# Opening of a two-layer attention trunk on eight cores: where each tile's inverse root is made, where the norm's row is read, and in which order the value pieces run

## The chip, the cores and the metric

One Trainium2 chip, all 8 cores, each with its own copy of the program. The metric is the device time of the slowest core in microseconds. TensorE is called PE, VectorE DVE, ScalarE ACT, GpSimd POOL, and SyncE, which only issues DMAs here, SP.

## The reference

Two layers over 1024 rows of width 1024. Each layer is

- `h = x / sqrt(mean(x*x) + 1e-6) * norm_g` (a root for each row, a gain for each column);
- `proj = h @ w_in`, cut into queries, keys, values and output gates of branch A (8 heads, chunked attention over 9 chunks of 64 with a clipped relative-position bias) and of branch B (8 query and 2 key heads, rotary positions, a window of 128, a sink), and two gates for the merge;
- each branch's output times `silu(z)`, through its own projection, times the sigmoid of its gate; the sum through `w_out`, added to `x`.

At the end stands one more rmsnorm with `final_g`. The rotary tables are the sine and cosine of position times frequency.

## The kernel before

Each core computes its own tile of 128 output rows and everything that tile depends on: layer 0 for tiles 0 to 7 of its window (keys and values) and 3 to 7 (queries and gates), layer 1 for tiles 3 to 7 and, from the scores on, tile 7 alone. The order of all work is written out by hand, engine by engine; semaphores tie the five programs together, and an engine that waits holds back everything that stands behind the wait in its own program.

Products keep float32 accuracy by splitting both sides into a high and a low part and adding three matmuls (high by high, high by low, low by high; `mm3`, L891 to L894). So each weight block of 128x1024 is split: the high copy by ACT or POOL (L1228, L787), the low part by POOL or DVE (L793, L1518).

The opening of layer 0 goes over the tiles in the order `HT[0]`, that is 3, 4, 5, 6, 7, 0, 1, 2 (here called turns 0 to 7). For each turn:

1. ACT sums the squares of the row (`squares`, L1215).
2. The root: DVE reduces and scales the sum (L1487, L1489), ACT takes the square root (`root`, L1222), DVE takes the reciprocal and makes one Newton step (L1496, L1491 to L1494, L1497). `ROOTS` lets turns 3 and 4 share one such chain, and turns 5, 6 and 7 another.
3. DVE scales the tile: `over_rms` (L1505) multiplies x, the root and the gain row `norm_row`. That row was spread over the partitions by a matmul (L1135) and copied from PSUM to SBUF by ACT (L1383).
4. PE transposes the tile in eight 128x128 blocks into two banks of PSUM (`h_transposes`, L905).
5. ACT copies the high part out (`h_hi`, L1233), DVE the low part (`h_lo`, L1511).
6. PE makes the value piece of that tile: 24 matmuls of 256 columns into a third bank (`piece`; for turn 0 `first_piece`, L1120 to L1127). `piece` waits for the tile's low part before its first matmul. ACT and DVE evacuate the piece (L1248, L1526).

PE's program here is: transposes 0 and 1, first piece, transposes 2, piece 1, transposes 3, piece 2, and so on to piece 7, then the key pieces of head pair 0 (three, with 384, 320 and 320 columns), its two query pieces, the first seven chunks of the next key piece, and the first scores (L979). `bank(n)` gives a piece one of three banks in turn, `bank_free(n)` waits until the piece three before it has been evacuated.

Beside it: DVE writes the bias rows (L1477, L1479) at turn 5; SP then writes them to DRAM, expands them there and, when that has ended, loads them per head; POOL adds corner masks and the padding row (`with_pad`, L825), which the first scores' maxima need. The loads of weight blocks 4 and 5 wait for the last value piece. POOL splits blocks 2 and 3 only once six tiles are scaled. The 17 angle steps of the rotary tables (`angle_step`, L1443) stand on DVE behind the last value piece; the two sines on ACT behind them, with a table load on either side, and ACT's copies of the first key pieces behind that.

In layer 1 the same chain (one root per tile) stands between the last five output products; POOL splits weight blocks `LATE0` to `NW + 3` and two more there.

## Time and profile before

| | us |
|---|---|
| median of the 2 runs shown | 792.44 |
| lowest, highest | 755.33, 829.55 |
| the profiled execution | 756.05 |
| span of its slowest core (6) | 754.3 |
| spans of cores 0 to 3 | 744.5 to 748.6 |
| spans of cores 4 to 7 | 751.3 to 754.3 |
| PE, DVE, ACT, POOL busy in core 6's span | 97%, 50%, 37%, 47% |

The profiled execution took 756.05 us, 1.75 us more than the span of its slowest core, which is what lies around the instructions. All times below are on core 6, counted from the start of its span. The granted clock is TensorE's, as a share of 2.4 GHz: mean 0.979 to 0.981 on cores 4 to 7 and 0.990 to 0.994 on cores 0 to 3. A busy matmul is not a matmul at its peak, so the gap between PE's rows, and what ended it, says more than its busy share.

### The profile page before, as it was taken

The numbers are of one execution on the slowest core, as the hardware profiler recorded it, in microseconds if no ns is written. First come the engines' busy times: TensorE is split into PE (matmuls) and PEld (weight loads), VectorE is DVE, ScalarE is ACT, GpSimd is POOL, SyncE is SP. The second block draws the span as 40 slices with busy tenths as digits, with TensorE's granted clock in tenths as the row PEclk, the third lists the DMA queues.
The fourth block names the chain that finished last, engine by engine and source line by source line (L and its number), as shares of the span: only waits on it lengthen the run. The fifth ranks groups of instructions, "written<-read, shape, count | busy, mean of one in ns | idle before, by whom it ended". The sixth has DMA issues, their size and how long they took to land.

```text
span 754.3 us, 12425 instructions; the slowest of 8 cores (744.5 to 754.3 us)
## 1 busy us (share of the span) xinstructions
PE 734.7 (97%) x4794; PEld 698.1 (93%) x4794; DVE 377.2 (50%) x935; ACT 282.5 (37%) x679; POOL 355.0 (47%) x311
## 2 busy tenths in 40 slices
PE   7999999999999999999999999999999999999996
PEld 5898999999999999999999999998888899989885
DVE  5874776666888877678111111012155325563322
ACT  6525675565555555444011010112212324343202
POOL 2316876655868358687445541740881025231000
PEclk9999999999999999999999999999899999999999
DMA  8324315302121141112222210416424044586850
GB/s 243 123 82 128 125 48 127 105 29 66 54 70 55 43 141 56 57 58 61 80 84 58 83 57 29 140 56 189 156 102 146 1 148 157 194 287 226 268 204 29
DMA packets 26076, 82.32 MB, mean 109 GB/s; under 512 B 3969, under 2 KB 4737, under 8 KB 26018
## 3 DMA queue, kind: packets, MB, share of 16 engines
q1 hardware_dynamic: 26018, 81.52, 33.8%
q8 instruction: 39, 0.64, 0.3%
q14 instruction: 19, 0.16, 0.1%
HBM read 79.76 MB, written 5.82 MB: 113 GB/s over the span
## 4 chain that ended last, share of the span: by engine, by line
PE 82%; DVE 8%; issue 3%; ACT 3%; DMA 2%; SPq 1%; POOL 0%; DVEq 0%; ACTq 0%; POOLq 0%
PE acc L892 20%; PE acc L894 20%; PE acc L893 20%; PE acc L937 6%; PE acc L1017 2%; PE acc L1004 2%; DMA xt<-x 2%; PE acc L1196 2%; PE acc L1185 2%; PE acc L979 1%; PE acc L980 1%; DVE pt L1636 1%; PE acc L992 1%; DVE xt L1505 1%; DVE s L1608 1%
## 5 line engine op out<-in xcount | busy, mean ns | idle before, releaser
L892 PE MATMUL acc<-hTb,w_hi 128*128 128x320 f32 x576 | 180.5, 313 | 1.0 <-DVE k L1533 1.0
L894 PE MATMUL acc<-hTb,w_lo 128*128 128x320 f32 x576 | 179.6, 312 | 0.0
L893 PE MATMUL acc<-hTb,w_hi 128*128 128x320 f32 x576 | 179.6, 312 | 0.0
L793 POOL TENSOR_TENSOR w_lo<-w_raw,w_hi 128x1024 fp32r<-128x1024 f32 x60 | 148.1, 2468 | 15.4 <-ACT w_hi L1228 11.1
L787 POOL TENSOR_SCALAR w_hi<-w_raw 128x1024 fp32r<-128x1024 f32 x52 | 57.8, 1112 | 150.5 <-DMA w_raw<-weights 134.2
L892 PEld LDWEIGHTS acc<-hTb,w_hi 128*128 128x128 f32 x576 | 110.0, 191 | 1.3 <-issue 1.3
L893 PEld LDWEIGHTS acc<-hTb,w_hi 128*128 128x128 f32 x576 | 110.1, 191 | 0.0
L894 PEld LDWEIGHTS acc<-hTb,w_lo 128*128 128x128 f32 x576 | 110.0, 191 | 0.0
L892 PE MATMUL acc<-w_hi,hTb 128*128 128x256 f32 (+1 forms) x248 | 75.9, 306 | 0.4
L825 POOL TENSOR_TENSOR bm<-bias,pad_f 128x640 f32<-128x640 f32 (+1 forms) x48 | 74.0, 1543 | 0.9
L894 PE MATMUL acc<-w_hi,hTb 128*128 128x256 f32 (+1 forms) x248 | 74.5, 300 | 0.0
L893 PE MATMUL acc<-w_lo,hTb 128*128 128x256 f32 (+1 forms) x248 | 74.4, 300 | 0.0
L841 POOL TENSOR_SCALAR s<-s,small 128x640 f32<-128x640 f32 (+1 forms) x48 | 37.6, 784 | 77.5 <-DVE small L1624 77.3
L1317 ACT ACTIVATE s<-s,small 128x640 f32<-128x640 f32 (+1 forms) x48 | 39.0, 812 | 62.2 <-DVE small L1608 61.9
L1636 DVE TENSOR_TENSOR pt<-acc,pt 128x384 fp32r<-128x384 f32 (+2 forms) x88 | 41.0, 504 | 35.3 <-ACT pt L1334 35.1
L1740 DVE SCALAR_TENSOR_TENSOR merged<-gate,acc 128x640 f32<-128x640 f32 x8 | 6.6, 822 | 103.6 <-PE acc L894 103.6
L892 PEld LDWEIGHTS acc<-w_hi,hTb 128*128 128x128 f32 x248 | 47.3, 191 | 2.4 <-issue 1.0
L894 PEld LDWEIGHTS acc<-w_hi,hTb 128*128 128x128 f32 x248 | 47.3, 191 | 1.6
L893 PEld LDWEIGHTS acc<-w_lo,hTb 128*128 128x128 f32 x248 | 47.3, 191 | 1.4
L1334 ACT ACTIVATE pt<-acc 128x384 fp32r<-128x384 f32 (+2 forms) x88 | 35.4, 450 | 35.0 <-PE acc L1004 34.7
L1403 ACT ACTIVATE gate<-acc 128x640 f32<-128x640 f32 x16 | 11.3, 704 | 80.9 <-PE acc L894 80.9
L937 PE MATMUL acc<-w_raw,h 128*128 128x256 f32 x176 | 41.1, 388 | 0.0
(218 smaller groups left out, 1558.2 us busy)
## 6 DMA issues: line engine op xcount, KB each, us to landing
w_raw<-weights SPq DMA_DIRECT2D x94, 512.0 KB, 4.8
wy_raw<-weights SPq DMA_DIRECT2D x12, 512.0 KB, 6.5
bias<-bias_dram SPq DMA_DIRECT2D x16, 320.0 KB, 4.1
xt<-x SPq DMA_DIRECT2D x8, 512.0 KB, 12.1
wo_raw<-weights SPq DMA_DIRECT2D x6, 512.0 KB, 8.7
bias_dram<-ext_dram SPq DMA_DIRECT2D x1, 2560.0 KB
xr<-x SPq DMA_DIRECT2D x5, 512.0 KB, 10.8
wx_raw<-weights SPq DMA_DIRECT2D x4, 512.0 KB, 9.4
```

The lines of the kernel that those rows point to most:

```text
L787: pool.tensor_scalar(hi, raw, 1.0, 1.0, ALU.mult, ALU.mult).then_inc(hi_pool, 1)
L793: pool.tensor_tensor(lo, raw, hi.bitcast(F32), ALU.subtract).then_inc(lo_pool, 1)
L825: pool.tensor_tensor(bm_of(t)[:, 0:w], bias[head(t) % BIAS_BUFS][:, SW - w:SW], pad_f[:, k0:k0 + w], ALU.add).then_inc(bm_done, 1)
L841: pool.tensor_scalar(s, s, rinv[:, i, 0:1], 1.0, ALU.mult, ALU.mult).then_inc(pr_done, 1)
L892: pe.matmul(dst, stat[0], mov[0], start=first, stop=False)
L893: pe.matmul(dst, stat[0], mov[1], start=False, stop=False)
L894: return pe.matmul(dst, stat[1], mov[0], start=False, stop=last)
L937: mm = pe.matmul(bank(n)[:, 0:256], h7[:, k, :], whole_pair(x.blocks[0], k), start=k == 0, stop=k == KC - 1)
L1004: mm = pe.transpose(tr_bank(g)[:, j * P:j * P + P], s_of(t)[:, a:a + P], ident[:, :])
L1317: act.activation(s, s, ACT.Exp, bias=nmax[:, i, 0:1], scale=-1.0, accum_out=esum[:, i, 0:1]).then_inc(ex_done, 1)
L1334: act.activation(dst, src, copy).then_inc(ph_done, 1)
L1636: dve.tensor_tensor(lo, src, hi.bitcast(F32), ALU.subtract).then_inc(pl_done, 1)
```

## The change

- Root: ACT's squares are scaled by 1/32 before squaring, so that the accumulated sum is the mean. POOL adds epsilon (for layer 1 also the second half's sum) and raises the result to the power -0.5. DVE's and ACT's steps of the chain go, except for the last norm. Each tile has its own root; none is shared.
- Gain row of layer 0: `over_rms` reads it from PSUM (banks 4 and 5); ACT's copy of it goes. For that, value pieces use banks 6 and 7 alone, each waits for the piece two before it, and the first key piece waits for the last value piece's evacuation.
- Value pieces 1 to 7: for each, the 16 matmuls on the tile's high part come first, then the 8 on its low part; the wait for the low part moves between them.
- Orders: ACT copies the high part of turn 0 ahead of the two weight blocks. DVE does its low parts of turns 0 and 1 ahead of the scalings of turns 2 and 3, the bias rows at turn 4, and 13 of the 17 angle steps between turns 5, 6 and 7. POOL splits block 2 between the roots of turns 6 and 7 and block 3 behind it, and waits for the padding row after that. SP issues the frequencies and positions ahead of the last tile, and the padding row behind it.
- Layer 1: POOL makes the roots, one behind each of the splits of blocks `NW` to `NW + 3`, and one more.
- ACT's warm-up loads the table of Sin instead of Sqrt, and ahead of layer 1's squares that of Exp; the later load of Exp there goes.

```diff
-ROOTS = [(0, [3], 1), (0, [4], 2), (0, [5], 3), (0, [6, 7], 5), (0, [0, 1, 2], 8),
-         (1, [3], 14), (1, [4], 15), (1, [5], 16), (1, [6], 17), (1, [7], 18), (2, [7], 22)]
-ROOT1 = 5
+ROOT1, ROOT2 = len(HT[0]), len(HT[0]) + len(HT[1])
...
+        ROOT_OF_D = D ** -0.5
+        minus_half = small[:, 274:275]
+        gain_psum = acc[:, 4:6, :]
...
         def bank(n):
-            return acc[:, 5 + n % 3, :]
+            return acc[:, 6 + n % 2 if n < len(HT[0]) else 5 + n % 3, :]
...
             load(3)
-            sp.dma_start(pad_f[:, :], pad.to_broadcast([P, SEQ])).then_inc(pad_in, 16)
-            load_x(0, HT[0][7])
             sp.dma_start(freq[:, :], rope_freq.to_broadcast([P, HALF])).then_inc(rope_in, 16)
             with nc.allow_non_contiguous_dma(reason="a few KB"):
                 sp.dma_start(pos_i[:, :], positions.rearrange("(m p) -> p m", p=P)).then_inc(rope_in, 16)
+            load_x(0, HT[0][7])
+            sp.dma_start(pad_f[:, :], pad.to_broadcast([P, SEQ])).then_inc(pad_in, 16)
...
+                step(pool.memset(minus_half, -0.5))
...
+            def inverse_root(l, i):
+                t = HT[l][i]
+                mean, y = ssq[:, l, t:t + 1], rstd[:, l, t:t + 1]
+                if l == 0:
+                    pool.wait_ge(sq_done, i + 1)
+                    pool.tensor_scalar(mean, part_sq[:, l, t, 0:1], EPS, 1.0, ALU.add, ALU.mult).then_inc(root_sum, 1)
+                else:
+                    pool.wait_ge(sq_done, len(HT[0]) + len(HT[1]) + i + 1)
+                    pool.tensor_scalar(mean, part_sq[:, l, t, 0:1], part_sq[:, l, t, 1:2], EPS, ALU.add, ALU.add).then_inc(root_sum, 1)
+                pool.wait_ge(root_sum, HT0[l] + i + 1)
+                pool.tensor_tensor(y, mean, minus_half, ALU.pow).then_inc(rt_done, 1)
...
             masks()
+            inverse_root(0, 0)
+            inverse_root(0, 1)
             split_lo(1)
+            for i in range(2, 7):
+                inverse_root(0, i)
+            split(2)
+            inverse_root(0, 7)
+            split(3)
             pool.wait_ge(pad_in, 16)
-            pool.wait_ge(xs_done, 6)
-            split(2)
-            split(3)
             for n in range(4, EARLY):
...
             steps(0)
-            for n in range(LATE0, NW + 4):
+            for n in range(LATE0, NW):
                 split(n)
+            for i in range(len(HT[1])):
+                if i < 4:
+                    split(NW + i)
+                inverse_root(1, i)
...
             def bank_free(n):
-                x, m = PIECES[n], n - 3
+                x, m, first = PIECES[n], n - 3, len(HT[0])
+                if n == first + 1:
+                    pe.wait_ge(xs_done, first)
+                    return
+                if n <= first + 2:
+                    m = {first: first - 1, first + 2: first - 2}.get(n, n - 2)
...
+            def value_piece(n):
+                x = PIECES[n]
+                i = HT[0].index(x.tiles[0])
+                bank_free(n)
+                dst, rows = bank(n)[:, 0:2 * P], h_rows(x.tiles[0])
+                pe.wait_ge(ht_hi, i + 1)
+                for k in range(KC):
+                    hi, lo = w_side(x.blocks[0], 2, k)
+                    pe.matmul(dst, rows[0][:, k, :], hi, start=k == 0, stop=False)
+                    pe.matmul(dst, rows[0][:, k, :], lo, start=False, stop=False)
+                pe.wait_ge(ht_lo, i + 1)
+                for k in range(KC):
+                    mm = pe.matmul(dst, rows[1][:, k, :], w_side(x.blocks[0], 2, k)[0], start=False, stop=k == KC - 1)
+                mm.then_inc(pj_done, 1)
...
             for i in range(1, len(HT[0])):
-                piece(V_FIRST[0][i], 0, KC)
+                value_piece(V_FIRST[0][i])
...
-                act.activation(junk[l][:, n_squares[0] % 2, 0:cols], x_tile(min(l, 1), t)[:, c0:c0 + cols], ACT.Square,
+                act.activation(junk[l][:, n_squares[0] % 2, 0:cols], x_tile(min(l, 1), t)[:, c0:c0 + cols], ACT.Square, scale=ROOT_OF_D,
                                accum_out=part_sq[:, l, t, part:part + 1]).then_inc(sq_done, 1)
...
-            act.activation(warm[:, 1:2], warm[:, 0:1], ACT.Sqrt)
-            for step, i in (("sq", 0), ("root", 0), ("gain", 0), ("sq", 1), ("root", 1), ("w", 0), ("w", 1), ("hi", 0), ("sq", 2),
-                            ("root", 2), ("hi", 1), ("v", 0), ("sq", 3), ("sq", 4), ("root", 3), ("hi", 2), ("sq", 5),
-                            ("v", 1), ("sq", 6), ("hi", 3), ("sq", 7), ("root", 4), ("v", 2), ("hi", 4), ("v", 3),
-                            ("hi", 5), ("v", 4), ("hi", 6), ("v", 5), ("hi", 7), ("v", 6), ("v", 7)):
+            act.activation(warm[:, 1:2], warm[:, 0:1], ACT.Sin)
+            for step, i in (("sq", 0), ("sq", 1), ("hi", 0), ("w", 0), ("w", 1), ("hi", 1), ("sq", 2), ("sq", 3), ("sq", 4),
+                            ("v", 0), ("hi", 2), ("sq", 5), ("v", 1), ("sq", 6), ("hi", 3), ("v", 2), ("hi", 4), ("sq", 7),
+                            ("v", 3), ("hi", 5), ("v", 4), ("hi", 6), ("v", 5), ("hi", 7), ("v", 6), ("v", 7)):
...
-                elif step == "gain":
-                    act.wait_ge(gain_ps, 1)
-                    act.activation(norm_row[0][:, :], acc[:, 5:7, :].rearrange("p b c -> p (b c)"), copy).then_inc(gain_set, 1)
...
-                if f >= 5:
-                    root(ROOT1 + f - 5)
...
-                    dve.wait_ge(xs_done, len(HT[0]))
...
             def over_rms(l, i):
                 t = HT[l][i]
                 dst = xs7[:, :] if l == 1 and t == QT[1][0] else x_tile(l, t)
-                dve.scalar_tensor_tensor(out=dst, in0=x_tile(l, t), scalar=rstd[:, l, t:t + 1], in1=norm_row[l][:, :],
-                                         op0=ALU.mult, op1=ALU.mult).then_inc(xs_done, 1)
+                dve.wait_ge(rt_done, HT0[l] + i + 1)
+                if l == 0:
+                    dve.scalar_tensor_tensor(out=halves(dst), in0=halves(x_tile(l, t)), scalar=rstd[:, l, t:t + 1],
+                                             in1=gain_psum, op0=ALU.mult, op1=ALU.mult).then_inc(xs_done, 1)
+                else:
+                    dve.scalar_tensor_tensor(out=dst, in0=x_tile(l, t), scalar=rstd[:, l, t:t + 1], in1=norm_row[:, :],
...
-            inverse_root(0)
-            dve.wait_ge(gain_set, 1)
+            dve.wait_ge(gain_ps, 1)
             over_rms(0, 0)
-            inverse_root(1)
             over_rms(0, 1)
             split_lo(0)
-            split_lo(1)
             h_lo(0, 0)
-            for i in (2,):
-                inverse_root(i)
-                over_rms(0, i)
             h_lo(0, 1)
+            over_rms(0, 2)
+            over_rms(0, 3)
             evac_lo(V_FIRST[0][0])
-            inverse_root(3)
-            over_rms(0, 3)
             for i in range(2, len(HT[0])):
                 h_lo(0, i)
-                if i == 3:
-                    inverse_root(4)
-                evac_lo(V_FIRST[0][i - 1])
                 if i + 2 < len(HT[0]):
                     over_rms(0, i + 2)
-                if i == 5:
+                if i == 4:
                     bias_rows()
+                evac_lo(V_FIRST[0][i - 1])
+                for a in {5: range(2), 6: range(2, 8), 7: range(8, 13)}.get(i, ()):
+                    wait(dve, tab, a)
+                    angle_step(a)
             evac_lo(V_FIRST[0][-1])
+            for a in range(13, TAB_STEPS):
+                wait(dve, tab, a)
+                angle_step(a)
...
-            for i in range(TAB_STEPS):
-                wait(dve, tab, i)
-                angle_step(i)
...
-                inverse_root(ROOT1 + i)
                 over_rms(1, i)
```

## Rows read from the trace of the kernel before

**Rows 1.** The page: busy time by engine, then the chain that ended last.
```profile
PE 734.7 (97%) x4794; PEld 698.1 (93%) x4794; DVE 377.2 (50%) x935; ACT 282.5 (37%) x679; POOL 355.0 (47%) x311
...
PE 82%; DVE 8%; issue 3%; ACT 3%; DMA 2%; SPq 1%; POOL 0%; DVEq 0%; ACTq 0%; POOLq 0%
```
**Rows 2.** Busy us by stretch: PE, weight load, DVE, ACT, POOL; clock, DMA share, GB/s.
```profile
100.00:337.00 237.00, 235.02 (x1811) 234.03 (x1810) 174.42 (x508) 134.34 (x365) 157.52 (x165) 1.00 0.24 72
```
**Rows 3.** Timeline of PE to 72 us: start, us, line, shapes, [idle before <-releaser].
```profile
9.29 1.97 PE L905 MATMUL acc<-ident,xt 128*128 128x128 f32 x8
...
18.87 1.09 PE L905 MATMUL acc<-ident,xt 128*128 128x128 f32 x8 [1.72 <-DVE xt L1505]
...
24.38 0.36 PE L892 MATMUL acc<-w_hi,hTb 128*128 128x256 f32 x1
...
28.12 0.36 PE L892 MATMUL acc<-w_hi,hTb 128*128 128x256 f32 x1
...
42.50 0.36 PE L892 MATMUL acc<-w_hi,hTa 128*128 128x256 f32 x1 [0.66 <-DVE hTa L1511]
...
48.33 0.34 PE L892 MATMUL acc<-hTa,w_hi 128*128 128x384 f32 x1
...
60.73 0.39 PE L892 MATMUL acc<-hTb,w_hi 128*128 128x320 f32 x1 [1.04 <-DVE k L1533]
...
71.98 0.41 PE L979 MATMUL acc<-k,q 128*128 128x384 f32 x1 [0.33 <-DVE q L1541]
```
**Rows 4.** Timeline of ACT: the second weight copy, and squares of tiles 5 and 2.
```profile
11.68 1.06 ACT L1228 ACTIVATE w_hi<-w_raw 128x1024 fp32r<-128x1024 f32 x1 [1.01 <-DMA w_raw<-weights]
14.79 1.06 ACT L1215 ACTIVATE junk<-xt 128x1024 f32<-128x1024 f32 x1 [1.13 <-DMA xt<-x]
15.75 0.19 ACT L1215 ACTIVATION_READ_ACCUMULATOR junk<-xt 128x1 f32 x1
...
27.00 1.06 ACT L1215 ACTIVATE junk<-xt 128x1024 f32<-128x1024 f32 x1 [1.44 <-DMA xt<-x]
```
**Rows 5.** Timeline of DVE: a scaling and the low part behind it.
```profile
17.52 1.28 DVE L1505 SCALAR_TENSOR_TENSOR xt<-xt,small,norm_row 128x1024 f32<-128x1024 f32 x1
18.73 1.22 DVE L1511 TENSOR_TENSOR hTb<-acc,hTb 128x1024 fp32r<-128x1024 f32 x1
```
**Rows 6.** Timeline of POOL and DVE, two pairs that run beside each other.
```profile
12.90 2.46 POOL L793 TENSOR_TENSOR w_lo<-w_raw,w_hi 128x1024 fp32r<-128x1024 f32 x1 [10.23 <-ACT w_hi L1228]
13.69 1.23 DVE L1511 TENSOR_TENSOR hTb<-acc,hTb 128x1024 fp32r<-128x1024 f32 x1 [0.57 <-ACT hTb L1233]
...
32.74 2.40 POOL L793 TENSOR_TENSOR w_lo<-w_raw,w_hi 128x1024 fp32r<-128x1024 f32 x1
32.83 3.40 DVE L1505 SCALAR_TENSOR_TENSOR xt<-xt,small,norm_row 128x1024 f32<-128x1024 f32 x1
```
**Rows 7.** Groups of POOL with shapes kept apart: count, busy us, mean ns, idle before.
```profile
L787 POOL TENSOR_SCALAR w_hi<-w_raw 128x1024 fp32r<-128x1024 f32 x52 | 57.8, 1112 | 150.5 <-DMA w_raw<-weights 134.2 <-DVE xt L1505 16.3
...
L834 POOL COPY s<-small 128x2 f32<-128x2 f32 x24 | 5.1, 212 | 6.7 <-PE acc L1007 3.8 <-PE acc L1004 3.0
```
**Rows 8.** Timeline of ACT and DVE: table load, last value piece's evacuation, four angle steps.
```profile
48.93 1.28 ACT L1391 ACT_TABLE_LOAD   x1
...
48.95 0.42 DVE L1526 TENSOR_TENSOR v_st<-acc,v_st 128x256 fp32r<-128x256 f32 x1 [2.46 <-ACT v_st L1248]
...
51.32 1.80 DVE L1460 SCALAR_TENSOR_TENSOR ang<-turns,ang 128x256 f32<-128x256 f32 x4
```
**Rows 9.** Timeline of DVE and POOL: the bias rows, and the first masked biases.
```profile
40.88 0.34 DVE L1479 TENSOR_SCALAR ext<-table 16x384 f32<-16x384 f32 x1
...
68.58 2.82 POOL L825 TENSOR_TENSOR bm<-bias,pad_f 128x512 f32<-128x512 f32 x2
```
**Rows 10.** Timeline of DVE and PE: a scaling and the first transposes of layer 1.
```profile
552.30 1.61 DVE L1505 SCALAR_TENSOR_TENSOR xr<-xr,small,norm_row 128x1024 f32<-128x1024 f32 x1
...
560.79 1.04 PE L905 MATMUL acc<-ident,xr 128*128 128x128 f32 x8
```

More of the change, by code:

```diff
@@ L1134, in _ @@
             for h in range(2):
-                mm = pe.matmul(acc[:, 5 + h, :], ones[0:1, :].bitcast(F32), gain_0[:, 512 * h:512 * h + 512], start=True, stop=True)
+                mm = pe.matmul(gain_psum[:, h, :], ones[0:1, :].bitcast(F32), gain_0[:, 512 * h:512 * h + 512], start=True, stop=True)
             mm.then_inc(gain_ps, 1)
@@ L1214, in squares, with last_root @@
                 n_squares[0] += 1
-                act.activation(junk[l][:, n_squares[0] % 2, 0:cols], x_tile(min(l, 1), t)[:, c0:c0 + cols], ACT.Square,
+                act.activation(junk[l][:, n_squares[0] % 2, 0:cols], x_tile(min(l, 1), t)[:, c0:c0 + cols], ACT.Square, scale=ROOT_OF_D,
                                accum_out=part_sq[:, l, t, part:part + 1]).then_inc(sq_done, 1)
-            def root(i):
-                l, tiles, _ = ROOTS[i]
-                at_ = slice(tiles[0], tiles[-1] + 1)
-                act.wait_ge(ms_done, i + 1)
-                act.activation(rms[:, l, at_], ssq[:, l, at_], ACT.Sqrt).then_inc(rt_done, 1)
+            def last_root():
+                act.wait_ge(ms_done, 1)
+                act.activation(rms[:, DEPTH, ST - 1:ST], ssq[:, DEPTH, ST - 1:ST], ACT.Sqrt).then_inc(rt_done, 1)
             def split_hi(n):
@@ L1405, in _ @@
                 act.activation(mg[0][0][:, i, :], merged[i % 2][:, :], copy, scale=0.5).then_inc(mg_h, 1)
-            act.activation(warm[:, 1:2], warm[:, 0:1], ACT.Sqrt)
+            act.activation(warm[:, 1:2], warm[:, 0:1], ACT.Exp)
             for f, (c, tiles) in enumerate(O_UNITS[0]):
@@ L1422, in _ @@
                     h_hi(1, 3 + i)
-                if i == 1:
-                    act.activation(warm[:, 1:2], warm[:, 0:1], ACT.Exp)
             steps(1)
@@ L1434, in _ @@
                 squares(2, QT[1][0], 256 * c, 256, c)
-            root(ROOT1 + 5)
+            last_root()
         @block.vector
         def _(dve):
-            n_roots = [0]
             a0, a1 = ang[:, 0, :], ang[:, 1, :]
@@ new lines, in last_inverse_root @@
+            def last_inverse_root():
+                at_ = slice(ST - 1, ST)
+                ms, y, t = ssq[:, DEPTH, at_], rstd[:, DEPTH, at_], rsq[:, DEPTH, at_]
+                dve.wait_ge(sq_done, len(HT[0]) + len(O_UNITS[0]) + len(O_UNITS[1]))
+                dve.tensor_reduce(ms, part_sq[:, DEPTH, at_, :], mybir.AxisListType.X, ALU.add).then_inc(ms_in, 1)
+                dve.wait_ge(ms_in, 1)
+                dve.tensor_scalar(ms, ms, EPS, None, ALU.add).then_inc(ms_done, 1)
+                dve.wait_ge(rt_done, ROOT2 + 1)
+                dve.reciprocal(y, rms[:, DEPTH, at_]).then_inc(rs_done, 1)
+                dve.wait_ge(rs_done, 1)
+                dve.tensor_scalar(t, y, y, ms, ALU.mult, ALU.mult).then_inc(rs_done, 1)
+                dve.wait_ge(rs_done, 2)
+                dve.tensor_scalar(t, t, -0.5, 1.5, ALU.mult, ALU.add).then_inc(rs_done, 1)
+                dve.wait_ge(rs_done, 3)
+                dve.tensor_scalar(y, y, t, None, ALU.mult).then_inc(rs_done, 1)
+                dve.wait_ge(rs_done, 4)
```

38 lines of the change are left out of this document (9 added, 29 removed).

## The prediction

> **What bounds the kernel now.** First the page: PE is busy for 97% of the span and carries 82% of the chain that ended last [rows 1]. So an edit pays only where PE stands still. Second, busy time by stretch: from 100 to 337 us PE is busy for 235.02 of 237.00 us [rows 2], so time is to be found ahead of that. Third, PE's own timeline to the first scores [rows 3], where the brackets say what ended each stand. What matters is the pace: between the first matmuls of value pieces 2 and 3, with nothing to wait for, lie 28.12 - 24.38 = 3.74 us (one piece and one set of transposes). From transposes 2 (18.87) piece 1 would start 0.8 us later (the pace of 3.74 less a piece's 2.9) and piece 6 five paces on, at 38.4. It starts at 42.50, so 4.1 us are lost there. Pieces 6 and 7 then run closed up to the key pieces: 48.33 - 42.50 = 5.83 us. A last stand of 1.04 us follows at 60.73, ahead of the query pieces; the first scores start at 71.98.
>
> What makes those 4.1 us: piece 1 waits for the low part of its tile, which DVE makes only behind the scaling of the next one (18.73 + 1.22 [rows 5]); the last square waits for its tile until 27.00 [rows 4] and three roots wait for it together; and one scaling takes 3.40 us instead of 1.28 because POOL's low part of a weight block runs beside it for 2.40 us [rows 5, 6].
>
> **Change, part by part.**
>
> *The root.* The squares of turn 2 end at 15.94 [rows 4], its scaling starts at 17.52 [rows 5]: 1.58 us for seven small instructions on two engines. Now POOL runs two, with three hand-overs. No row shows a power on POOL. Below, the nearest row is its small copy, 0.21 us [rows 7]; above, its longest instruction, two inputs of 128x1024, 2.46 us [rows 6]. An operand of one column is nearest to the small copy; I take 0.4 us for the power, as it is more than a copy, 0.2 for the sum and some 0.1 a hand-over: 0.9 us, so 0.7 less than now for turn 0 (transposes 0 at 8.6 instead of 9.29).
>
> *ACT's order.* Transposes 0 take 1.97 us [rows 3], so the high copy of turn 0 runs from 10.6 to 11.6 and pushes the two weight copies of 1.06 us each [rows 4] to 13.7; the second now ends at 12.74. POOL's low part of that block, 2.46 us [rows 6], then ends at 16.25 and not at 15.36. The root of turn 2 stands behind it on POOL: its data is there at 15.94, it starts at 16.25 and gives 17.1. Transposes 2 follow the scaling as now, 1.35 us after its start, at 18.45: 0.4 us gained. The first piece ends near 17.4, covered.
>
> *Low parts last, and DVE's order.* The low parts of turns 0 and 1 now go ahead of the scalings of turns 2 and 3. Piece 1 no longer waits; it starts at 18.45 + 0.8 = 19.25; now it can't before 18.73 + 1.22 = 19.95 [rows 5].
>
> *Gain row from PSUM.* DVE's cost stays near 1.28 us. The low part reads PSUM and SBUF and takes 1.23 us in the midst of POOL's 2.46, while the scaling with two SBUF operands takes 3.40 beside POOL's 2.40 [rows 6]. So I take it that the new scalings are not held up, and the two stands they caused go. ACT's copy of the row (hidden now) goes too.
>
> *Roots of their own, last tile earlier on SP's queue.* Walking ACT, DVE and POOL forward at the durations above, the scalings of turns 3 to 7 end near 19.3, 22.5, 27.7, 30.1 and 34. PE asks for them at 22.2, 25.9, 29.7, 33.4 and 37.1. The tightest margin is 2 us. The square that waited until 27.00 has 8 us of slack, so whether positions, now ahead of it in the queue, delay it by a microsecond decides nothing. POOL's splits of blocks 2 and 3 (1.1 + 2.4 us each) end near 33, ten us before use; the padding row behind them is needed only at the biases. So PE keeps its pace from piece 1: piece 6 at 19.25 + 5 x 3.74 = 37.95, **4.55 us earlier** than 42.50, key pieces due at 43.8.
>
> *The bank of the first key piece.* It is the last value piece's. PE now stands until ACT and DVE have evacuated it: in the rows that ends at 48.95 + 0.42 = 49.37 [rows 8], 1.04 us behind the moment at which PE went on (48.33). **+1.04 us**, new. The 13 early angle steps stand on DVE in waits it has anyway; each is of the kind of the four that take 1.80 us together [rows 8]; the last five of them (2 us) end with the last value piece and could add a few tenths.
>
> *Angles earlier.* Four steps are left behind the last evacuation (44.85): 1.8 us, then two sines (like the 0.42 us of an evacuation of as many columns) and a table load of 1.28 us [rows 8]: ACT is free near 49. PE asks for the first key piece's bank only after all three, which take 60.73 - 1.04 - 48.33 = 11.36 us: at 56.2. The stand of 1.04 us at 60.73 goes: **-1.04 us**. Should Square need another table set than Sin, each load falls in idle time of ACT, ahead of the first tile or ahead of the sines: nothing.
>
> *Bias rows a turn earlier.* They end at 41.2 now, and the first masked bias at 70.0 (half of a pair of 2.82) [rows 9], 28.8 us later. Now near 31 + 28.8 = 60, where the first scores want it at 67.4. Covered.
>
> *Layer 1.* The first scaling ends at 552.30 + 1.61 = 553.9, its transposes run at 560.79 without a stand [rows 10]: 6.9 us of slack. POOL's roots stand between splits there, so a scaling can be held for one split of 3.5 us. Two more splits and the first corner masks slip behind the last root, beside the value pieces of that layer and ahead of the key pieces and scores that use them. Nothing, in both directions. The removed ACT and DVE steps are idle-engine time: nothing.
>
> **Sum** against the profiled execution: 756.05 - 4.55 + 1.04 - 1.04 = 751.5 us. That execution lies close to the lower of the two runs shown (755.33); their median, 792.44, is half way to a run of 829.55, and I forecast runs like the lower one. Behind the first scores PE is the bound, so the gain should carry to the end.
>
> **Where the skill speaks against it.** POOL's first low part of a weight block took 2.46 us, the next 2.40 [rows 6]: no surcharge on a first use. The Trainium skill, GPSIMD Engine Reference, "Instruction dispatch", says that the first call to a freshly loaded kernel also pays an instruction fetch of some 6 us. If the power were such a call, the sum by the page would be some 757.
>
> **Rivals.**
> - *A first use costs d.* Turn 0's root delays transposes 0, through them the weight copies, POOL's low part and the root of turn 2: everything moves by d, less up to 0.9 us that transposes 0 save if they no longer fall in the slow start. It uses up the gain at d = 5.4. Against: the first low part's row. 752 to 757; 0.08.
> - *The power is slow each time (p up to 2.46).* It counts twice ahead of piece 1, for turn 0 and for turn 2: 751.5 + 2(p - 0.4), at most 755.6. 0.15.
> - *Slower: POOL's roots become the pace.* Place: turns 2 to 7, one after the other. From p + 0.5 over 3.74 us POOL sets the pace; the gain is gone at p = 2.7, and at p = 5 the root of turn 7 (with block 2's split of 3.5 us ahead of it) comes at about 56, the key pieces at 63 instead of 48.3: near 770.5; past 771 from 5.1. Against: the one row of few columns, 0.21 us [rows 7]. 0.05.
> - *The lock stays.* The scalings of turns 5 to 7 are held by POOL's splits, which now run from 24.5 to 33 in their midst: 2.1 us each, less the margins of some 2: 753 to 754. Against: the pair at 13 us [rows 6]. 0.05.
> - *The gain is handed back behind the first scores*, in the first nine steps, which hang on hand-overs between engines and on loads. For: that PE is the bound is read only from 100 us on [rows 2]. Against: all that these steps wait for moves with PE. 753.5 to 756; 0.12.
> - *More is saved* (power of 0.2 us, shorter first transposes): 750; 0.05.
>
> **Numbers.** The forecast, a gain of 3.5 to 5.5 us, has 0.50. Range 747.5 to 757: down to a gain of 8.5 us, past the 4.1 + 1.04 us of stands and the 0.9 of slow transposes, with the spread between executions; up to the first-use case. It leaves out some 0.15. A measurement of this kernel can tell about 2% (15 us) from no change. Faster by that would take more than all of PE's missing time here: 0.02. Slower by it: 0.04, the slow power and mishaps like it. Within: 0.94.
>
> **What would show it.** Right: transposes 2 at 18.2 to 18.7; pieces 1 to 6 at 3.74 us with no stand; scalings all near 1.28 us; a stand of 1 us at the first key piece near 44 and none ahead of the query pieces; first scores at 67 to 68; after that the same distances as before. Wrong: a power over 1 us on POOL; scalings over 2 us beside POOL's splits; the last value piece evacuated late because angle steps are ahead of it; the first scores waiting for the biases; a stand ahead of layer 1's transposes.

## The result and the profile after

The changed kernel took **752.29 us** (median of 11 runs) against 755.81 us (median of 10 runs of the kernel before, taken beside it). The ratio is **0.9955, 95% interval 0.9944 to 0.9965**: 3.4 us less, with an interval of 2.6 to 4.2 us: faster by more than nothing, and by much less than 2%. The profiled execution took 751.24 us, with a span of 749.1 us on its slowest core, now core 4; that is 4.8 us below the profiled execution before. In some executions the cores of one die run at a lower granted clock and take longer; these are left out of every ratio here, and where they left too few an experiment has no ratio. Core 0, on which the experiments are read, has a granted clock of 1.00 up to 70 us in every one of them.

The page of the changed kernel (of core 4, where [rows 1] are of core 6), busy time by engine and the shares of the chain that ended last:

```profile
PE 733.1 (98%) x4794; PEld 698.5 (93%) x4794; DVE 366.1 (49%) x873; ACT 276.1 (37%) x664; POOL 366.8 (49%) x338
...
PE 90%; DVE 5%; ACT 3%; issue 2%; POOL 1%; DVEq 0%; POOLq 0%; ACTq 0%
```

Beside [rows 1]: DVE has 62 instructions fewer and POOL 12 us more of work, and PE's share of the chain has gone from 82% to 90%. A stand is a time in which PE waits; this is what removed stands look like.

PE's timeline on core 6, the core of [rows 3] (start, us, line, shapes, and in brackets the stand and what ended it):

```profile
6.65 2.50 PE L1153 MATMUL acc<-ident 128*128 128x128 f32 x10
9.25 1.80 PE L929 MATMUL acc<-ident,xt 128*128 128x128 f32 x8
...
18.87 1.09 PE L929 MATMUL acc<-ident,xt 128*128 128x128 f32 x8 [0.95 <-DVE xt L1535]
...
19.72 0.36 PE L986 MATMUL acc<-w_hi,hTb 128*128 128x256 f32 x1
...
23.47 0.36 PE L986 MATMUL acc<-w_hi,hTb 128*128 128x256 f32 x1
...
38.45 0.36 PE L986 MATMUL acc<-w_hi,hTa 128*128 128x256 f32 x1
...
45.46 0.41 PE L916 MATMUL acc<-hTa,w_hi 128*128 128x384 f32 x1 [1.03 <-DVE v_st L1559]
...
56.75 0.31 PE L916 MATMUL acc<-hTb,w_hi 128*128 128x320 f32 x1
...
68.33 0.41 PE L1024 MATMUL acc<-k,q 128*128 128x384 f32 x1
```

Between the first matmuls of value pieces 1 and 6 (19.72 and 38.45) lie five paces and not one stand: 18.73 us, where before it was 22.4. The transposes of turn 2 start at 18.87, exactly as before. The stand of 1 us ahead of the first key piece (45.46) is new, the one ahead of the query pieces (56.75) is gone. The first scores start 3.65 us earlier than on this core before; on the mean of the eight cores 67.96 instead of 71.73, **3.77 us** earlier. That is the gain; it is all made ahead of the first scores. Piece 6 itself starts 4.05 us earlier on core 6. The cores have also drawn together: piece 6 starts between 41.22 and 43.58 before, and between 37.78 and 38.45 after.

POOL's timeline, same core. The power is L842, the sum with epsilon L837, a weight block's low part L795:

```profile
6.96 0.19 POOL L837 TENSOR_SCALAR small<-small 128x1 f32<-128x1 f32 x1 [4.13 <-ACT junk L1260]
7.24 0.56 POOL L842 TENSOR_TENSOR small<-small 128x1 f32<-128x1 f32 x1
...
14.08 2.51 POOL L795 TENSOR_TENSOR w_lo<-w_raw,w_hi 128x1024 fp32r<-128x1024 f32 x1 [3.52 <-ACT w_hi L1271]
16.68 0.19 POOL L837 TENSOR_SCALAR small<-small 128x1 f32<-128x1 f32 x1
16.95 0.55 POOL L842 TENSOR_TENSOR small<-small 128x1 f32<-128x1 f32 x1
...
26.32 2.40 POOL L795 TENSOR_TENSOR w_lo<-w_raw,w_hi 128x1024 fp32r<-128x1024 f32 x1
...
31.58 2.41 POOL L795 TENSOR_TENSOR w_lo<-w_raw,w_hi 128x1024 fp32r<-128x1024 f32 x1
```

ACT's timeline, same core: the end of the first square, the two weight copies, the end of the square of turn 2:

```profile
6.59 0.19 ACT L1260 ACTIVATION_READ_ACCUMULATOR junk<-xt 128x1 f32 x1
...
12.01 2.00 ACT L1271 ACTIVATE w_hi<-w_raw 128x1024 fp32r<-128x1024 f32 x2
...
15.76 0.20 ACT L1260 ACTIVATION_READ_ACCUMULATOR junk<-xt 128x1 f32 x1
```

DVE's timeline, same core: scalings (L1535), the second bias row (L1510) and the last value piece's evacuation (L1559):

```profile
7.92 1.28 DVE L1535 SCALAR_TENSOR_TENSOR xt<-xt,small,acc 128x1024 f32<-128x1024 f32 x1 [7.92 <-POOL small L842]
...
17.54 2.47 DVE L1535 SCALAR_TENSOR_TENSOR xt<-xt,small,acc 128x1024 f32<-128x1024 f32 x2 [0.95 <-POOL small L842]
...
26.39 1.27 DVE L1535 SCALAR_TENSOR_TENSOR xt<-xt,small,acc 128x1024 f32<-128x1024 f32 x1
...
31.63 2.57 DVE L1510 TENSOR_SCALAR ext<-table 16x384 f32<-16x384 f32 x1
...
44.89 0.43 DVE L1559 TENSOR_TENSOR v_st<-acc,v_st 128x256 fp32r<-128x256 f32 x1
```

Three readings. The scaling at 26.39 takes 1.27 us in the midst of POOL's low part at 26.32; before, such a pair took 3.40 [rows 6]. The root of turn 2 (16.68) starts right behind POOL's low part, which ended at 16.59, though ACT had its square ready at 15.96. And the bias row, which the change has moved beside POOL's low part at 31.58, takes 2.57 us instead of 0.34 [rows 9].

### The profile page after: what moved, and what is told of

Same layout as the page of the kernel before. It is cut to its first block, busy times and chain, and to the rows that moved or that the text cites. A ratio compares the mean times of both kernels' runs of the same rounds, so it can differ in the third digit from the quotient of the medians.

```text
span 749.1 us, 12367 instructions; the slowest of 8 cores (741.1 to 749.1 us)
## 1 busy us (share of the span) xinstructions
PE 733.1 (98%) x4794; PEld 698.5 (93%) x4794; DVE 366.1 (49%) x873; ACT 276.1 (37%) x664; POOL 366.8 (49%) x338
## 4 chain that ended last, share of the span: by engine, by line
PE 90%; DVE 5%; ACT 3%; issue 2%; POOL 1%; DVEq 0%; POOLq 0%; ACTq 0%
PE acc L916 21%; PE acc L917 20%; PE acc L918 20%; PE acc L966 8%; PE acc L1062 3%; PE acc L1049 3%; PE acc L1241 2%; PE acc L1230 2%; PE acc L1024 2%; PE acc L929 2%; PE acc L1025 2%; PE acc L1037 1%; DVE pt L1669 1%; PE acc L990 1%; PE acc L987 1%
## 5 line engine op out<-in xcount | busy, mean ns | idle before, releaser
L795 POOL TENSOR_TENSOR w_lo<-w_raw,w_hi 128x1024 fp32r<-128x1024 f32 x60 | 150.4, 2506 | 9.3 <-ACT w_hi L1271 5.0
L916 PE MATMUL acc<-w_hi,hTb 128*128 128x256 f32 (+1 forms) x216 | 66.6, 308 | 0.0
L918 PE MATMUL acc<-w_hi,hTb 128*128 128x256 f32 (+1 forms) x216 | 65.5, 303 | 0.0
L917 PE MATMUL acc<-w_lo,hTb 128*128 128x256 f32 (+1 forms) x216 | 65.4, 303 | 0.0
L918 PEld LDWEIGHTS acc<-w_hi,hTb 128*128 128x128 f32 x216 | 41.2, 191 | 1.6
L917 PEld LDWEIGHTS acc<-w_lo,hTb 128*128 128x128 f32 x216 | 41.3, 191 | 1.4
L916 PEld LDWEIGHTS acc<-w_hi,hTb 128*128 128x128 f32 x216 | 41.2, 191 | 1.4
```

What stands on the lines that cost most here:

```text
L795: pool.tensor_tensor(lo, raw, hi.bitcast(F32), ALU.subtract).then_inc(lo_pool, 1)
L916: pe.matmul(dst, stat[0], mov[0], start=first, stop=False)
L917: pe.matmul(dst, stat[0], mov[1], start=False, stop=False)
L918: return pe.matmul(dst, stat[1], mov[0], start=False, stop=last)
```

## Experiments

All distances and starts are read on core 0 unless said otherwise. In the changed kernel core 0 has its transposes of turn 2 at 18.62, piece 6 at 38.19, the first key piece at 45.20 and the first scores at 67.65. Three groups of four kernels ran on three chips, each group beside its own runs of the kernel before (some 746.6, 754.4 and 745.9 us). So times compare only within a group; distances on PE compare across them. All ratios are to the kernel before, not to the changed kernel.

### The bank of the last value piece

```diff
-            return acc[:, 6 + n % 2 if n < len(HT[0]) else 5 + n % 3, :]
+            return acc[:, 7 - n % 2 if n < len(HT[0]) else 5 + n % 3, :]
...
-                    m = {first: first - 1, first + 2: first - 2}.get(n, n - 2)
+                    m = {first: first - 2, first + 2: first - 1}.get(n, n - 2)
```

> The changed kernel with the two banks of the value pieces swapped: the last value piece lies in bank 6, the one before it in bank 7, which is the first key piece's. Theory: in the changed kernel PE stands ahead of the first key piece only because that bank's last user is the piece just ended; on core 0 last value piece to key piece takes 4.06 us (45.20 - 41.14) where PE needs 2.9. Swapped, it takes 2.9, the key and query pieces and the first scores move 1.1 to 1.2 us forward (first scores at 66.5 on core 0 instead of 67.65) and the kernel gains 1.1 us, about 751.2 where the changed kernel has 752.3. Rival: the stand is the angle steps' (five of them lie ahead of the evacuation on DVE), or the sines then come too late for the first key piece's evacuation and a stand of up to 1.1 us returns ahead of the query pieces: no gain.

Measured: ratio to the kernel before 0.9924 (0.9904 to 0.9944). The first key piece starts 2.88 us behind the seventh value piece instead of 4.06, and the first scores at 66.45. PE's timeline, and its only wait from 20 to 75 us (us in total, times, the longest):

```profile
44.07 0.34 PE L916 MATMUL acc<-hTa,w_hi 128*128 128x384 f32 x1
...
PE acc L1024 <- DVE q L1574: 0.3, 1, 0.3
```

So the new stand is the bank that the first key piece shares with the last value piece. It is worth 1.2 us, and no stand comes up behind it.

### The order of the high part and the weight copies

```diff
-            for step, i in (("sq", 0), ("sq", 1), ("hi", 0), ("w", 0), ("w", 1), ("hi", 1),
+            for step, i in (("sq", 0), ("sq", 1), ("w", 0), ("hi", 0), ("w", 1), ("hi", 1),
```

> The changed kernel with ACT's copy of weight block 0 ahead of the high part of turn 0 again (block 1 stays behind it). Theory: ACT idles from 9.0 to 11.0 while block 0 has landed at 9.2, so POOL's low part of block 1 starts 0.9 us earlier, and the root of turn 2, which stands behind it on POOL, is then bound by its own squares: transposes 2 at 18.0 on core 0 instead of 18.62, everything behind it 0.6 to 0.8 us earlier, the kernel near 751.6. Rival: transposes 2 are bound by the landing of their tile or by DVE's low parts: 0.

Measured: no ratio; the one time that counts is 740.27 us, with some 746.6 for the kernel before. First the two weight copies in the changed kernel on this core, then ACT, POOL and PE with the edit:

```profile
11.77 1.99 ACT L1271 ACTIVATE w_hi<-w_raw 128x1024 fp32r<-128x1024 f32 x2
...
11.44 1.05 ACT L1271 ACTIVATE w_hi<-w_raw 128x1024 fp32r<-128x1024 f32 x1
...
12.56 2.40 POOL L795 TENSOR_TENSOR w_lo<-w_raw,w_hi 128x1024 fp32r<-128x1024 f32 x1 [3.08 <-ACT w_hi L1271]
15.05 0.19 POOL L837 TENSOR_SCALAR small<-small 128x1 f32<-128x1 f32 x1
...
17.25 1.09 PE L929 MATMUL acc<-ident,xt 128*128 128x128 f32 x8 [0.95 <-DVE xt L1535]
```

The second weight copy ends at 12.49 instead of 13.76, and with it go POOL's low part, the root behind it and the transposes of turn 2, which start at 17.25 instead of 18.62. On this core that is more than I had expected (18.0); the mean of the eight cores is 17.72, against 18.65 in the changed kernel. The first scores follow at 66.31.

### Both, and the changed kernel beside them

> Both edits together. The two stands lie one behind the other on PE's path, so the gains should add: 1.1 + 0.7 = 1.8 us, about 750.5; first scores on core 0 near 65.8. Rival: the dies that already run near their power limit answer a closer-packed PE with a lower granted clock, so cores 0 to 3 gain 1.8 us and cores 4 to 7, which set the time, one or less.

Measured: 0.9911 (0.9895 to 0.9928), first scores at 65.19. The two gains add, and the rival of a lower granted clock doesn't show: up to the first scores no core of this chip has one in this trace. On a third chip the changed kernel and this version then ran in one group:

> The changed kernel itself, once more, as the control of the three runs beside it. Expected of it: the ratio of 0.9955 to the kernel before, the value pieces 1 to 6 within 18.72 us, 4.06 us from the seventh value piece to the first key piece, no stand ahead of the query pieces and first scores at 67.65 us on core 0.

> Both edits of the two earlier runs once more, now timed beside the changed kernel on one chip: the banks of the last two value pieces exchanged, and the first weight copy of ScalarE put ahead of the first high part. My theory: the 1.18 us stand ahead of the first key piece and about 0.6 to 1.2 us ahead of the third tile's transposes both come off and stay off, so first scores at 65.2 us on core 0 against 67.65, and some 2.0 to 3.2 us of 750 between this kernel and the changed one (0.996 to 0.997 of it). Rival: what separated them before was the chip and not the edit; then the two times agree within 0.5 us.

Measured: the changed kernel 741.75 us, 0.9942 (0.9930 to 0.9955); the version with both edits **739.88 us**, 0.9926 (0.9911 to 0.9941). First scores on the mean of eight cores: 67.55 and 65.64, 1.91 us apart; the times are 1.87 apart. That is just below my 2.0, and on core 0 the first scores came at 66.30 and not at 65.2. Core 0 shows one reason. Its second weight block landed late in this execution:

```profile
12.73 1.06 ACT L1271 ACTIVATE w_hi<-w_raw 128x1024 fp32r<-128x1024 f32 x1 [0.40 <-DMA w_raw<-weights]
...
18.52 1.10 PE L929 MATMUL acc<-ident,xt 128*128 128x128 f32 x8
```

The order on ACT can give only as much as the weight's landing leaves. This version has the shortest times of all; that it beats the changed kernel rests on the traces more than on the times, as the two intervals overlap and two of its six times (741.82 and 741.84) are like those of the changed kernel.

### High and low parts in turn, as before

```diff
-                value_piece(V_FIRST[0][i])
+                piece(V_FIRST[0][i], 0, KC)
```

> The changed kernel with value pieces 1 to 7 as they were: wait for the low part first, then high by high, high by low, low by high for each of the eight steps. Theory: with DVE's new order the low part of each tile is done before its piece could start (turn 3 on core 4: low part ends 26.4, piece starts 27.2), so the order of the matmuls gives nothing: 0.0 us on piece 6, within 0.2. Rival, as the change has it: the low part is what a piece waits for, and pieces 1 to 6 start some tenths later each, 1 to 2 us in all.

**This theory fell.** The first scores come at 69.43, 1.8 us later. There is no ratio; the one time that counts is 743.34 us, with some 746.6 for the kernel before. Pieces 1 to 6 take 19.83 us instead of 18.72, and the sixth to the seventh 3.77 instead of 2.95. PE's waits and DVE's timeline:

```profile
PE acc L916 <- DVE hTa L1544: 1.5, 2, 0.9
...
31.14 2.57 DVE L1510 TENSOR_SCALAR ext<-table 16x384 f32<-16x384 f32 x1
33.63 0.41 DVE L1559 TENSOR_TENSOR v_st<-acc,v_st 128x256 fp32r<-128x256 f32 x1
33.97 1.20 DVE L1544 TENSOR_TENSOR hTa<-acc,hTa 128x1024 fp32r<-128x1024 f32 x1
...
40.20 1.34 DVE L1491 SCALAR_TENSOR_TENSOR ang<-turns,ang 128x256 f32<-128x256 f32 x3
41.46 1.22 DVE L1544 TENSOR_TENSOR hTa<-acc,hTa 128x1024 fp32r<-128x1024 f32 x1
```

Two low parts (L1544) come too late, each behind other work that the change itself put ahead of it: the bias row of 2.57 us, and angle steps. To tell the two apart, the same edit ran with all angle steps behind the last low part (`bias_rows()` stayed where it is):

```diff
-                for a in {5: range(2), 6: range(2, 8), 7: range(8, 13)}.get(i, ()):
-                    wait(dve, tab, a)
-                    angle_step(a)
...
-            for a in range(13, TAB_STEPS):
+            for a in range(TAB_STEPS):
```

> The value pieces take each chunk's high and low part in turn, as before the change, and all of the angle steps are put behind the last low part. With the value pieces alone so arranged, pieces 1 to 6 took 19.83 us instead of 18.72 and the sixth to the seventh 3.77 instead of 2.95. My theory: the low parts of the last tiles come late because VectorE does other work ahead of them, first the two bias rows, one of which takes 2.6 us beside GpSimd's split, then the angle steps. Without the angle steps ahead of them the seventh piece is in time, so 2.95 to 3.1 us from the sixth to it, while some 0.7 to 1.1 us of the delay in pieces 1 to 6 stay with the bias rows; first scores at about 68.6 to 68.9 us on core 0 (69.43 in the earlier run, 67.65 in the changed kernel). Rival: the reading of the chunks in turn is itself slower or the low parts are late for another reason, such as the evacuations; then both delays stay, 3.77 us and first scores at 69.4.

Measured: 742.95 us, 1.20 more than the changed kernel beside it. The sixth to the seventh piece takes 2.95 us again; pieces 1 to 6 still take 19.84. All other pieces keep their pace of 3.74 to 3.75 us, so reading the parts in turn is not slower in itself. PE has one such wait left:

```profile
PE acc L916 <- DVE hTa L1544: 0.9, 1, 0.9
```

The expected 0.7 to 1.1 is 1.1. So 0.8 us came from the angle steps, which this run took away. The other 1.1 us is put down to the bias rows from DVE's timeline, where the late low part follows the held row and an evacuation; no run moved the rows. Reading the low parts last hides both. (The first scores, 69.92 on core 0, are no measure here: this core's transposes of turn 2 happened to start a microsecond late.)

### The gain row in SBUF, roots shared, roots on DVE

The gain row copied by ACT and read from SBUF, the banks as in the changed kernel. The copy stands behind ACT's first square, and DVE's first scaling waits for it, so that the transposes of turn 0 start at 9.16 instead of 8.95:

```diff
+                elif step == "gain":
+                    act.wait_ge(gain_ps, 1)
+                    act.activation(halves(norm_row0[:, :]), gain_psum, copy).then_inc(ident_s, 1)
...
-                                             in1=gain_psum, op0=ALU.mult, op1=ALU.mult).then_inc(xs_done, 1)
+                                             in1=halves(norm_row0[:, :]), op0=ALU.mult, op1=ALU.mult).then_inc(xs_done, 1)
```

> The changed kernel with the gain row copied to SBUF by ACT (behind the first squares) and read there by the scalings; banks and all orders as changed. Theory: a scaling with two SBUF operands waits for POOL's running instruction to end; the scalings of turns 5, 6 and 7 meet POOL's splits of blocks 2 and 3 and take 2 to 3.4 us instead of 1.28, and transposes 5 to 7 come late: piece 6 on core 0 near 40.5 instead of 38.19, the kernel 1.5 to 2.5 us slower than the changed one. Rival: the splits only slow the scalings within their slack of 2 us: 0 to 0.5.

Measured: 0.9952 (0.9935 to 0.9970). From the transposes of turn 2 to piece 6 it takes 20.59 us instead of 19.57. The first line is PE's wait for a bank, for the evacuation of the piece two before; then the timelines of POOL and DVE:

```profile
PE acc L987 <- DVE v_st L1564: 0.7, 1, 0.7
...
26.39 2.39 POOL L796 TENSOR_TENSOR w_lo<-w_raw,w_hi 128x1024 fp32r<-128x1024 f32 x1
...
26.45 3.40 DVE L1540 SCALAR_TENSOR_TENSOR xt<-xt,small,norm_row 128x1024 f32<-128x1024 f32 x1
...
19.65 1.28 POOL L838 TENSOR_SCALAR small<-small 128x1 f32<-128x1 f32 x1
...
19.60 1.28 DVE L1540 SCALAR_TENSOR_TENSOR xt<-xt,small,norm_row 128x1024 f32<-128x1024 f32 x1 [0.72 <-POOL small L843]
```

With one operand moved back, the same instruction takes 3.40 us again in the same place. The mechanism stands; its worth is 1.0 us on this stretch, not the 1.5 to 2.5 that I had expected. I had expected three held scalings; only that of turn 5 was, while those of turns 6 and 7 took 1.39 and 1.26 us. The last pair of rows shows the hold the other way round: POOL's sum for a root, begun 0.05 us after DVE's scaling, took 1.28 us instead of 0.19.

The roots of turns 5, 6 and 7 not made until all squares are there:

```diff
-                    pool.wait_ge(sq_done, i + 1)
+                    pool.wait_ge(sq_done, len(HT[0]) if i > 4 else i + 1)
```

> The changed kernel, but POOL's roots of turns 5, 6 and 7 all wait for the squares of turn 7, as the shared chain did before. Theory: the last squares end at 29.5, the root of turn 5 at 30.4, so transposes 5 come at 31.7 instead of 30.1: +1.6 us on pieces 5 and 6 on every core, and POOL's splits of blocks 2 and 3 slip by 5 us within their slack. The kernel +1.6 us. Rival: PE was the bound there anyway, under 0.5.

Measured: 0.9957 (0.9942 to 0.9972); 1.74 us more between the transposes of turn 2 and piece 6, first scores at 69.61. The stand is where the roots were awaited together:

```profile
31.65 1.09 PE L929 MATMUL acc<-ident,xt 128*128 128x128 f32 x8 [1.51 <-DVE xt L1535]
```

A root for each tile, but made of small steps on DVE with ACT's square root between, as before the change:

```diff
+                dve.tensor_scalar(ms, part_sq[:, 0, HT[0][i], 0:1], EPS, None, ALU.add).then_inc(r_ms, 1)
+                dve.wait_ge(r_sq, i + 1)
+                dve.reciprocal(y, rms[:, 0, at_]).then_inc(r_rs, 1)
...
-            inverse_root(0, 0)
-            inverse_root(0, 1)
```

In this run ACT's warm-up loads the table of Sqrt again, and POOL's splits of blocks 2 and 3 wait for seven squares.

> The changed kernel with layer 0's roots back on DVE and ACT, one chain for each tile (DVE adds epsilon, ACT square root, DVE reciprocal and three Newton steps), everything else as changed. Theory: each chain takes some 1.5 us of DVE's time; DVE needs 2.7 us a tile beside it and PE's pace is 3.74, so DVE becomes the bound from turn 4 on by some 0.5 us a tile, and the first scaling starts 0.3 us later: piece 6 2 to 3.5 us later, the kernel +2 to +3.5. Rival: the chain fits into DVE's waits for the high parts, and what POOL's root costs behind the weight block's low part comes back: piece 6 within 0.5 us of the changed kernel.

Measured: 0.9976 (0.9963 to 0.9988), the largest loss of the three. The transposes of turn 0 start at 9.47, those of turn 2 at 19.46 (18.62), the first scores at 70.28 (67.65). PE's waits from 5 to 70 us:

```profile
PE acc L925 <- DVE xt L1552: 2.9, 4, 1.3
PE acc L912 <- DVE v_st L1576: 1.4, 1, 1.4
```

Not all of this is DVE's time for the roots: its first small step starts at 6.76 although the square ended at 5.97, as the wait for the gain row stands ahead of it in this edit, and that is in the 0.52 us of the first transposes.

No run of the changed kernel stands beside these three. The nearest in their group is the changed kernel with late angles, next, whose opening keeps the same pace: 750.08 us. Beside it the three medians, 750.29, 750.95 and 752.04, are 0.2, 0.9 and 2.0 us longer, and only the interval of the third is clear of its own. So the worths of 1.0, 1.7 and 2.6 us given below are distances on PE; the times bear out the last and don't resolve the first two.

### The angle steps

All seventeen behind the last low part, by the second edit above, once in the changed kernel and once with the two edits of the better version:

> The changed kernel with all 17 angle steps behind the last value piece's evacuation again. Theory: the first key piece's bank stand (1.1 us) has already moved the key pieces back, so the sines, their table load and the first key piece's evacuation end at 56.5, just when PE wants the bank at 56.5: 0 to 0.3 us, and not the 1.04 us that the sum of the prediction gives this part. Rival, the prediction's: the two stands add, +1.0 us, query pieces at 57.5 on core 0.

> The same two edits, and with them all of the angle steps of VectorE back behind the last low part. In the changed kernel this move cost nothing, 0.08 us. My theory: that was so because the stand ahead of the first key piece held the key pieces back and gave the sines time. With that stand gone the sines are late again: a stand of 0.9 to 1.2 us in front of the first query piece returns, first scores come at about 66.2 us on core 0, 1.0 later than in the run beside it, and the time is 0.5 to 1.2 us above it. Rival: the angle steps of the change are without worth in any arrangement; then first scores stay at 65.2 us.

Measured in the changed kernel: 0.9942 (0.9923 to 0.9961), the first scores at 67.73 against 67.65; nothing. Beside the better version: 740.43 us, 0.55 more than it; first scores on the mean of eight cores 66.38 against 65.64, 0.74 later, a little less than the 1.0 I expected. The stand is back, smaller than the 0.9 to 1.2 us I expected; PE's and ACT's timelines of that run:

```profile
55.28 0.39 PE L916 MATMUL acc<-hTb,w_hi 128*128 128x320 f32 x1 [0.65 <-DVE k L1566]
...
51.60 1.28 ACT L1430 ACT_TABLE_LOAD   x1
...
53.01 2.77 ACT L1297 ACTIVATE k<-acc 64x384 fp32r<-64x384 f32 x6
```

From the third key piece to the first query piece it takes 4.33 us instead of 3.52. In the changed kernel with late angles the same table load came later still, and cost nothing:

```profile
52.40 1.28 ACT L1430 ACT_TABLE_LOAD   x1
...
53.81 1.87 ACT L1297 ACTIVATE k<-acc 64x384 fp32r<-64x384 f32 x4
```

There, the bank's stand had put off the key pieces by 1.2 us, so ACT was free (53.8) before PE asked for the bank (56.5). The 1.04 us of the bank and the 1.04 us of the angles are not two terms: with the one paid, the other was already gone.

## Why the prediction was right, and where it was not

The predicted 751.5 us stands against 752.29 and, for the profiled execution, 751.24; both lie in the range of 747.5 to 757. The forecast was a gain of 3.5 to 5.5 us; the measured one is 3.4, just under its lower edge with an interval that reaches across it, and 4.3 on the chip of the last group. The mechanism was right: turns 3 to 7 lose their stands, and PE keeps its pace. Several of the terms were not, and part of the sum's fit is luck: on core 6 piece 6 came 4.05 us earlier, not 4.55, and the two terms of 1.04 us cancelled for another reason than the one given.

- **Pace and removed stands: right.** Five paces of 3.74 us, no stand; scalings of 1.27 us beside POOL's low parts. What each part carries of it: roots of their own for turns 5 to 7 1.7 us, the row in PSUM 1.0, low parts last 1.9; on DVE instead of POOL the roots would cost 2.6. These are distances on PE of core 0; they overlap, and their sum is more than the whole.
- **The root: mis-sized.** The power takes 0.56 us, not 0.4. From the square's end (6.78) to the scaling (7.92) lie 1.14 us, not 0.9, where before it took 1.58 [rows 4, 5]. There was no surcharge on the first use (0.56, then 0.55), so that rival is out, and so are the slow power and the pace set by POOL. The held scalings are out as well (1.27 us beside POOL's low part).
- **Transposes 0 at 8.6: failed.** On core 6 they start at 9.25, since the root is 0.24 longer than I had it and the first tile's square ended 0.5 us later in this execution. On a core where the scaling is early another bound comes up. Core 7, DVE's and PE's timelines:

```profile
7.28 1.28 DVE L1535 SCALAR_TENSOR_TENSOR xt<-xt,small,acc 128x1024 f32<-128x1024 f32 x1 [7.28 <-POOL small L842]
...
8.95 1.76 PE L929 MATMUL acc<-ident,xt 128*128 128x128 f32 x8
```

The scaling ends at 8.56, yet the transposes start at 8.95, and so they do to the hundredth on five of the eight cores. Until then PE works through its own warm-up matmuls, 2.50 us from 6.65 on in the timeline above; the ends of matmuls are modelled, so the two rows overlap. No run moved the warm-up; that it is the bound is read from the rows. I had looked for what the transposes wait for, and not at the queue in front of them.
- **Transposes 2 at 18.45, 0.4 us gained: failed.** On core 6 nothing was gained (18.87), and on the mean of the cores 0.6 us was *lost* (18.05 before, 18.65 after). The chain that I had walked (weight copies, POOL's low part, the root behind it) was the right one. Each link came some 0.3 us later than I had put it, because transposes 0 did. And I had taken core 6, which was late before, for all. Core 7 of the kernel before, PE's timeline:

```profile
17.02 1.09 PE L905 MATMUL acc<-ident,xt 128*128 128x128 f32 x8 [0.34 <-DVE xt L1505]
```

  There DVE began the root 0.17 us behind the square's end (13.96); after the change it waits for POOL's low part, and the transposes start at 18.51. With ACT's other order 0.6 to 0.9 us of it come back on the mean of the cores (17.72; in the last group 17.85 beside the changed kernel's 18.49).
- **Low parts last: right for piece 1, but far too small.** I had given it piece 1 alone. It hides 1.9 us more, in pieces that I had called on time, because I had costed the bias rows at 0.34 us each and the angle steps as filling only waits. How the 1.9 us divide between the two is told above.
- **Bias rows: half wrong.** Their result is in time, as predicted. That they would be held on DVE for 2.57 us I had not seen.
- **The bank: right.** +1.04 predicted; the stand measures 1.03 in the row and 1.2 us when removed. **Angles: wrong as a term.** -1.04 predicted, 0.08 measured. The stand at the query pieces does go, but in this kernel the bank's stand alone removes it. The sum came out, because the true sum of the two is the bank's delay less the query stand's, and that is near nothing with early angles or with late ones.
- **Handed back: in part.** Behind the first scores the rest of the span on cores 0 to 3 is the same within 0.4 us, so layer 1's part of the change gave and cost nothing that shows; PE has no wait from 500 to 640 us on core 0, before or after. On cores 4 to 7 of the profiled execution 0.3 to 0.7 us of the gain went between the first query piece and the first scores, where the granted clock was lower. Windows of 60 to 65 us of core 0, then core 4 (PE, weight load, DVE, ACT and POOL busy; clock; DMA share; GB/s):

```profile
60.00:65.00 5.00, 5.00 (x35) 5.00 (x34) 1.95 (x4) 2.99 (x7) 5.00 (x5) 1.00 0.08 30
...
60.00:65.00 5.00, 5.00 (x32) 5.00 (x31) 1.96 (x4) 2.07 (x5) 4.65 (x5) 0.81 0.06 22
```

PE is busy all through this stretch on both cores, and core 4 was granted 0.81 of 2.4 GHz in it. From its first query piece to its first scores it took 11.90 us, core 0 11.18. Before the change core 4 had 1.00 from 50 to 70 us. In the second group cores 4 and 5 had such a stretch near 60 us in all four kernels (0.81 from 60 to 64 us on core 4 with late angles); in the other two groups no core had one, and there the very same changed kernel had 1.00 on every core. So the change doesn't bring it about on every chip, and that it does on this one is not shown, with one trace of the kernel before. What lowers the clock in an execution stays open. It falls on these cores again later, at other moments before and after. Core 6's span ends 6.0 us shorter and core 4's only 2.2; at the first scores the two were 3.65 and 2.45 us ahead, so core 6 won another 2.3 us behind them and core 4 lost 0.2. The slowest core sets the time, and it was core 4.

## What to carry to other kernels

When a step is moved onto another engine, ask what stands ahead of it in that engine's order, and on every core: the core that was earliest before shows what can be lost. Two stands in a row are often one delay seen twice; removing the first makes the second real, so their terms must be worked out together, in the order in which the engine meets them. Work that fills an engine's waits may sit ahead of a hand-over that had no slack; reading the latest operand last in a matmul group buys that slack, here for 1.9 us.

## What the runs showed of the hardware

- **DVE and POOL hold each other, and a DVE instruction with one SBUF input can be held too.** The bias row (TENSOR_SCALAR, 16x384 float32, SBUF to SBUF) took 2.57 us beside POOL's two-input subtraction and 0.34 alone, while the scaling of 128x1024 with one operand in PSUM took 1.27 beside it and 3.40 with both in SBUF. I had counted inputs only. The Trainium skill, SBUF — State Buffer, "Who interferes with whom", names both kinds: DVE instructions with two SBUF inputs, and `tensor_scalar`, copies and casts in a 2-port mode, wait for a GpSimd instruction that holds the shared ports. The trace agrees: the bias row at 31.63 ends 0.2 us behind POOL's instruction of 31.58. The other way round, with the gain row in SBUF, POOL's sum at 19.65 ended with DVE's scaling at 20.9.
- **A power of 128x1 on POOL takes 0.55 to 0.57 us** in the changed kernel, the first like the last of 13. Beside a DVE scaling with two SBUF inputs one took 1.46 us. Had the first been a first call to a freshly loaded kernel, it would by the Trainium skill, GPSIMD Engine Reference, "Instruction dispatch", have paid some 6 us more; no such call is seen here.
- **One DMA issue held SP's queue for 9 us.** The issue of the last tile, now behind the positions, took 8.97 us (from 10.30) on core 6. Before, ahead of them, it took 0.65 and the positions themselves 3.96. Nothing waited for that tile: ACT's square of it started at 28.43 without a wait. What holds the issue is not shown; in the kernel before, an issue of two weight blocks took 8.13 us at 60.24.
